# Three adaptive rows behind each of three norms, and fewer in the attentions, in a two-block transformer kernel

## The edit

The rows of the two layers are placed anew. The first attention holds 21 rows (13 of the first layer, 8 of the second) in place of 24, the last attention 10 in place of 12. Behind the norm ahead of the first layer's MLP stand rows 21 to 23 of the first layer, behind the norm ahead of the second layer's projection rows 8 to 10 of the second, and behind the norm ahead of the second layer's MLP its rows 21 to 23. The identity turns ahead of the first products behind these norms are 14 in place of 26; those ahead of `conv` units stay 26. A rule on where a chunk is split walks back from a unit right behind rows, and a gated residual waits for the `ada` unit that holds its gate.

```diff
-TURNS_SCORE, TURNS_SPLIT = 18, 10
+TURNS_SCORE, TURNS_SPLIT, TURNS_BESIDE = 18, 10, 14
...
-    def ada(layer, chunks, size=GROUPS):
+    def ada(layer, lo, hi, size=GROUPS):
 
-        ns = [4 * c + i for c in chunks for i in range(4)]
+        ns = list(range(lo, hi))
...
-    def ada_in_gap(*ns):
+    def ada_in_gap(layer, *ns):
         for i, n in enumerate(ns):
-            put(dict(kind="ada_row", layer=1, n=n, i=i, four=ns, pan=("ada_w", 1, 0, KT, n * PW)))
-        return [dict(kind="ada", layer=1, n=ns[0], four=ns)]
+            put(dict(kind="ada_row", layer=layer, n=n, i=i, four=ns, pan=("ada_w", layer, 0, KT, n * PW)))
+        return [dict(kind="ada", layer=layer, n=ns[0], four=ns)]
...
-    attention(jobs, list(ada(0, (2, 3, 4, 5))) + list(ada(1, (0, 1))))
+    attention(jobs, list(ada(0, 8, 21)) + list(ada(1, 0, 8)))
     project_out("even_w_out", 0, 2, True)
     norm("n2", 0, 2 * N, "norm2_g", shift=3, scale=4)
     first = panel("mlp_w1", 0, 0, KT, 0)
-    turns = ada_in_gap(8, 9)
+    turns = ada_in_gap(0, 21, 22, 23)
     mlp(0, True, turns, first)
 
     norm("n1", 1, 2 * N, "norm1_g", shift=0, scale=1)
     first = panel("odd_w_in", 0, 0, KT, 0)
-    turns = ada_in_gap(10, 11)
+    turns = ada_in_gap(1, 8, 9, 10)
...
-    attention(last_heads, list(ada(1, (3, 4, 5))))
+    attention(last_heads, list(ada(1, 11, 21)))
...
     norm("n2", 1, N, "norm2_g", shift=3, scale=4)
+    first = panel("mlp_w1", 1, 0, KT, 0)
+    turns = ada_in_gap(1, 21, 22, 23)
     st = factored("attn", 0, "attn_norm", 2 * N)
-    mlp(1, False, after=st)
+    mlp(1, False, turns, first, after=st)
...
         elif loaded > at and c.name != "even_w_in":
 
-            at = min(loaded + 14, c.users[0] - 2)
+            at = c.users[0] - 2
+            while units[at].kind in ("relu2", "tok") and any(y.kind == "ada_row" for y in units[at - 3:at]):
+                at -= 1
+            at = min(loaded + 14, at)
...
                 elif k == "resid":
                     filled(dve, x.u)
                     kt = 2 * x.n + x.t
+                    of = 1 if x.key[1] == "odd_w_out" else x.layer
+                    if x.gate is not None:
+                        consumed(dve, index[("ada", of, 4 * x.gate + kt // 2)].u)
...
             def side_by_side(x, y, z):
 
                 bank_free(x)
-                keep_busy(TURNS_SCALE, x)
+                keep_busy(TURNS_SCALE if x.kind == "conv" else TURNS_BESIDE, x)
...
                 for of in (x, y):
                     bank_free(of)
-                keep_busy(TURNS_SCALE, x)
+                keep_busy(TURNS_SCALE if x.kind == "conv" else TURNS_BESIDE, x)
```

More of the change, by code:

```diff
@@ L2053, in _ @@
                             ins = V.scalar_tensor_tensor(h, b[:, v * N:(v + 1) * N],
-                                                         MOD[:, (1 if x.key[1] == "odd_w_out" else x.layer), x.gate * KT + kt, g:g + 1], h,
+                                                         MOD[:, of, x.gate * KT + kt, g:g + 1], h,
                                                          ALU.mult, ALU.add)
```

## The computation

```python
def _modulate(x, g, shift, scale):
    return _rms_norm(x, g) * (1 + scale) + shift

def first_block(x, c, ctx, c_ctx, ada_w, ada_b, norm1_g, norm2_g, ...):
    hx, hc = x, ctx
    for i in range(DEPTH):
        mx = (jax.nn.silu(c) @ ada_w[i] + ada_b[i])[:, None, :]
        mc = jax.nn.silu(c_ctx) @ ada_w[i] + ada_b[i]
        sx1, cx1, gx1, sx2, cx2, gx2 = jnp.split(mx, 6, axis=-1)
        sc1, cc1, gc1, sc2, cc2, gc2 = jnp.split(mc, 6, axis=-1)
        ax = _modulate(hx, norm1_g[i], sx1, cx1)
        ac = _modulate(hc, norm1_g[i], sc1, cc1)
        # yx, yc: attention and its output projection
        hx = hx + gx1 * yx
        hx = hx + gx2 * _mlp(_modulate(hx, norm2_g[i], sx2, cx2), mlp_w1[i], mlp_w2[i])
        if with_ctx:
            hc = hc + gc1 * yc
            hc = hc + gc2 * _mlp(_modulate(hc, norm2_g[i], sc2, cc2), mlp_w1[i], mlp_w2[i])
    return _rms_norm(hx, final_g)
```

## Baseline

| | |
|---|---|
| median of 3 runs | 1764.2 us (1763.06 to 1765.18) |
| profiled execution, its own time | 1763.03 us |
| span of the profile | 1761.2 us |
| TensorE busy | 1688.8 us, 96% |
| VectorE busy | 1096.2 us, 62% |
| ScalarE busy | 835.1 us, 47% |
| mean granted TensorE clock | 0.994 |
| HBM traffic over the span | 143 GB/s |
| chain that ended last | 87% TensorE, 7% VectorE, 3% ScalarE |

### Profiler output for the unedited kernel

One profiled execution on the slowest core, in us unless ns is written; L12 is line 12 of the kernel. 1 busy time (PEld: TensorE's weight loads), 2 busy tenths in 40 slices (PEclk: granted clock), 3 DMA queues, 4 the chain that ended last, 5 costly groups with the idle time before them and its releaser, 6 DMA issues.

```text
span 1761.2 us, 30066 instructions
## 1 busy us (share of the span) xinstructions
PE 1688.8 (96%) x11642; PEld 1459.2 (83%) x11642; DVE 1096.2 (62%) x2108; ACT 835.1 (47%) x1540; POOL 85.2 (5%) x90
## 2 busy tenths in 40 slices
PE   4999999999999999998999999999999999999998
PEld 2995567888888879985799998968999999689998
DVE  4436655634343445348776676767878757678786
ACT  3337754423232333236454454575645546755453
POOL 2100001000000012110100001001000000000000
PEclk8999999999999999999999999999999999999999
DMA  7818764333333333346556663614666536146662
GB/s 246 227 63 259 231 192 108 108 96 96 96 97 95 103 113 108 98 129 206 143 167 181 184 176 96 187 35 120 183 181 198 150 100 192 32 137 176 184 201 86
DMA packets 406252, 254.43 MB, mean 144 GB/s; under 512 B 8448, under 2 KB 405024, under 8 KB 406112
## 3 DMA queue, kind: packets, MB, share of 16 engines
q1 hardware_dynamic: 404576, 248.80, 48.2%
q0 software_dynamic: 1536, 3.71, 0.9%
HBM read 251.36 MB, written 1.11 MB: 143 GB/s over the span
## 4 chain that ended last, share of the span: by engine, by line
PE 87%; DVE 7%; ACT 3%; issue 2%; DMA 1%; SPq 0%; DVEq 0%; ACTq 0%
PE bank L2173 56%; PE bank L2190 15%; PE bank L2425 3%; PE bank L2340 2%; PE bank L2436 2%; PE bank L2446 2%; PE bank L2152 2%; DVE parts L1135 1%; PE bank L2200 1%; PE bank L2420 1%; ACT parts L1319 1%; DMA H<-ctx_t 1%; PE bank L2452 1%; PE bank L2461 1%; ACT PR L1510 0%
## 5 line engine op out<-in xcount | busy, mean ns | idle before, releaser
L2173 PE MATMUL bank<-AT,parts 128*128 128x256 f32 (+2 forms) x4128 | 603.9, 308 | 9.9 <-DVE parts L1135 3.1
L2173 PEld LDWEIGHTS bank<-AT,parts 128*128 128x128 f32 (+1 forms) x4128 | 561.1, 190 | 52.0 <-issue 10.0
L1135 DVE TENSOR_TENSOR parts<-raw,parts 128x1024 fp32r<-128x1024 f32 (+1 forms) x368 | 440.1, 1216 | 139.1 <-ACT parts L1319 138.2
L1319 ACT ACTIVATE parts<-raw 128x1024 fp32r<-128x1024 f32 (+1 forms) x368 | 372.9, 1042 | 300.7 <-PE bank L2173 167.2
L2173 PE MATMUL bank<-parts,AT 128*128 128x256 f32 x2112 | 258.4, 284 | 4.2 <-DVE WORK L1961 2.2
L2173 PEld LDWEIGHTS bank<-parts,AT 128*128 128x128 f32 x2112 | 255.4, 192 | 5.6 <-DVE WORK L1961 2.7
L2190 PE MATMUL bank<-HID,parts 128*128 128x256 f32 (+1 forms) x1216 | 215.7, 338 | 3.1 <-DVE HID L1817 3.1
L2190 PEld LDWEIGHTS bank<-HID,parts 128*128 128x128 f32 x1216 | 185.3, 188 | 31.4 <-DVE HID L1817 4.8
L2173 PE MATMUL bank<-HID,parts 128*128 128x512 f32 x768 | 175.5, 390 | 0.0
L2173 PEld LDWEIGHTS bank<-HID,parts 128*128 128x128 f32 x768 | 144.1, 188 | 30.3 <-issue 0.5
L2053 DVE SCALAR_TENSOR_TENSOR H<-bank,MOD,H 128x256 f32<-128x256 f32 x160 | 73.6, 481 | 122.0 <-PE bank L2173 111.7
(11 more groups left out here) (201 smaller groups left out, 1504.8 us busy)
## 6 DMA issues: line engine op xcount, KB each, us to landing
raw<-mlp_w SPq DMA_DIRECT2D x128, 512.0 KB, 4.2
raw<-ada_w SPq DMA_DIRECT2D x96, 512.0 KB, 4.8
raw<-w_up SPq DMA_DIRECT2D x88, 512.0 KB, 4.6
raw<-w_in SPq DMA_DIRECT2D x32, 512.0 KB, 4.5
raw<-w_down SPq DMA_DIRECT2D x32, 512.0 KB, 4.5
raw<-odd_w_in SPq DMA_DIRECT2D x24, 512.0 KB, 4.3
raw<-w_out SPq DMA_DIRECT2D x16, 512.0 KB, 4.9
raw<-even_w_in SPq DMA_DIRECT2D x12, 512.0 KB, 9.4
```

Of the source, the lines that this page charges most:

```text
L1135: ng.tensor_tensor(chunk_part(c, 1), chunk_raw(c), chunk_part(c, 0).bitcast(F32), ALU.subtract)\
L1319: return nc.scalar.activation(o, i, ACT.Copy)
L2173: ins = MM(out, stay, move, start=opens and kt == 0 and i == 0, stop=kt == kts - 1 and i == 2 and stops)
```

## On the chip

The edit cost 1.6% of the run time.

The changed kernel takes 1792.93 us (median of 4 runs, 1792.49 to 1793.36) against 1763.65 us before: ratio 1.0163, 95% interval 1.0151 to 1.0176, slower by 29.3 us. The span of its profile is 1790.7 us and the mean granted TensorE clock 0.983. TensorE's busy time hardly moved (1692.3 us); its share fell from 96% to 95%. Of the page: the engines, the granted clock by slices (before it was 9 in all but the first), and the DMA traffic.

A forecast was written before the change was run, and what follows sets the result against it. TensorE was taken to set the pace where the change acts. 25 us lost in three waits, 2 to 3 us won and perhaps 2 us more lost to a fallen clock gave 1788 us, range 1772 to 1800.

The forecast's parts named there:

- the load's wait: Behind the norms: the second panel loads only after row one is read, as first panel and three rows overfill six buffers.
- The sum: Behind the three norms: late second-panel splits lose 7.6, 11.4 and 5.9 us in TensorE's waits, together 25 us.
- a lower granted clock in the stalls: In the stalls behind the norms: perhaps 2 us more lost if the granted clock falls.
- The attentions' gain: First attention, without TensorE idle time: three rows fewer, minus 3 us; last attention, waiting for VectorE: two fewer, about nothing.
- 14 turns with three rows: In each wait behind a norm: three rows with 14 turns take about what two rows with 26 took.
- The way to the other side: Behind the norms: the second panel's split is done between the tiles after all, only the attention's gain remains, 1761.5 us.

## Review

### Why the prediction was right, and where its sum was short

The prediction was 1788 us, in a range of 1772 to 1800; the kernel took 1792.93 us, 29.3 us more than before.

**The main cause** is that the second panel's weights are ready late behind each of the three norms, as three rows overfill the ring of raw buffers. Three rows and the first panel need eight raw buffers and there are six, so the second panel's chunks take the two buffers of the first row, and the plan puts their split at the last row's unit, behind the norm's eight tiles on ScalarE and VectorE. TensorE works in program order on two or three products side by side, so it stalls there for 8.15, 11.93 and 5.46 us. With two rows behind each norm, which fit the ring, the stalls vanished and the kernel took 1765.93 us, 27.0 less. With three rows, the same loads and the same ring, but the split moved between the tiles, it took 1774.47 us, 18.5 less. So at the first two norms it is the place of the split that costs: there ScalarE split between the tiles without a wait, and the load was not late. At the third norm, whose tiles are half as wide and done sooner, ScalarE then waited 0.35 and 1.80 us for the two chunks to land, and of the 7.75 us that the stretch behind this norm had lost only 1.9 came back. There the load, which waits for the first row to be read, is late as well; the prediction named the load's wait, but counted the split alone.

The Trainium skill states, in "Trainium Architecture — The Big Picture", section "Inside one NeuronCore", that each engine has its own instruction stream and that the streams meet only through semaphores. The trace agrees: with the same rows and loads ScalarE began this split 8.8 us behind the norm's sums where it stood between the tiles (657.90 - 649.08), and 17.6 us behind them in the changed kernel (674.50 - 656.87), where it stood at the last row's unit.

**The stalls' size.** The sum had 7.6, 11.4 and 5.9 us for the three waits, 25 us together, at full clock. With identity turns inside the stalls, so at full clock, the three stretches were 8.23, 11.03 and 5.27 us longer than before, 24.5 us; the second holds the last attention too, which by itself gained 1.07 us there. The sum's terms stand, each to within 0.7 us.

**The clock's size.** The prediction allowed 2 us "perhaps" for a lower granted clock in the stalls. Filling the stalls with 70, 105 and 45 identity turns gave back 7.2 us (1792.93 to 1785.78); the three stretches of the two traces differ by 6.1 us. This is the term that was most mis-sized, and with 7.2 us in its place the sum comes to about 1793 us. What showed it in the trace: the granted clock fell from 1.00 to 0.50, that is from 2.4 to 1.2 GHz, by the end of each stall, and the 30 products behind the second stall took 4.84 us in place of 3.75. The Trainium skill says in "TensorE: Matmul & The Clock Gate", section "What's actually happening", that "the default state is throttled, and activity releases the throttle"; the windows behind the first stall agree, 0.50, 0.76 and then 1.00 as the products run on.

**The attentions' gain.** It was put at 2 to 3 us, all of it in the first attention. Measured are 1.16 us up to the first norm's sums and 1.08 us in the last attention, from its first scores to the third norm's sums (95.50 to 94.42 us). That the total comes near the forecast is luck: two errors cancel. The prediction took the first attention to be without idle time on TensorE, but before the change it ends with waits of 0.67 and 1.99 us. From its first scores to the end of the latter wait it takes 112.21 us before and 110.42 to 110.44 us in four traces with the change's 21 rows, so three rows less gave 1.8 us and not 3; 0.45 us of the rest is a new wait for ScalarE, and what is left stays open. Even that gain is not safe: in three of the four traces (stalls filled, split between the tiles, 26 turns) the granted clock behind that wait is down, which costs 1.6 us, and the sums start at 287.68 to 288.06 against 287.71 before.

**What the prediction passed over.** It took 14 turns with three rows for about as long as 26 with two, and so they are (4.5 and 4.9 us from the rows' start to the turns' end at the first norm). But with two rows the 12 missing turns do cost: two rows behind each norm took 1765.93 us with 14 turns and 1762.98 us with 26. In the changed kernel they don't matter: with 26 turns it took 1794.12 us.

**The way to the other side** was a second panel split between the tiles, at 1761.5 us. It did not come. Even with the split moved there by hand the kernel took 1774.47 us, as the second and the third wait still held stalls of 3.3 us and of 1.7 and 2.3 us, with the clock down to 0.57 and 0.50 behind them, the latter two with the chunks landing late.

### What to carry to other kernels

Before work is moved into a wait, count the buffers that its operands take from the stream of the work behind the wait: here one row more behind each of three norms took three rows off the attentions and still made the kernel 27 us slower, through the ring of raw buffers. Then follow the first operand that no longer fits to its place in the order of each engine that prepares it, and to the time at which its load can land: moving the split alone gave back 18.5 of those 27 us. The stalls that the move made were paid twice here, where TensorE is the bottleneck: once as idle time and once more in products at half clock (7.2 of 29.3 us).

### What the runs showed of the hardware

The granted clock reacts to short waits. Behind a wait of 2.59 us for a norm's first tile a window of 5 us had a granted clock of 0.66; behind one of 1.29 us, with 12 identity turns more ahead of it, 1.00. Identity turns kept the clock at 1.00 through stretches in which TensorE did little else for 11.6 us. In the changed kernel and in the run with turns inside the stalls, the same first attention ends with a wait of 1.99 us; the window behind it (237 to 242 us) had 1.00 in the one and 0.66 in the other, and 0.66 also in the runs with the split between the tiles and with 26 turns, so such a wait can go either way.
